# One exp per pair of attention units, and score banks regrouped in two pairs

## The edit

One activation takes the scores of both heads of a key block, 128x1024 over two neighbouring banks, and signals once. The score banks become 0 and 1 for even pairs, 2 and 3 for odd pairs; the products with V go to banks 4 and 5 (from 3 and 4), and the transposes of the mixed block to bank 5 (from 4). TensorE signals once per pair, behind its last matmul (of the mask, where there is one). ScalarE's exp of a pair stands at the even step, so the second unit's exp goes ahead of the recurrence's work of that step. The buffers of the exps keep their addresses.

```diff
--- before.py
+++ after.py
@@ -94,7 +94,6 @@
     if _t in MOD_AT:
         GEN.append(("mod", MOD_AT[_t]))
 
-S_BANK = [0, 1, 2, 5]
 BANK = {use: (k + 2) % 6 for k, use in enumerate(PRE)}
 BANK.update({use: 6 + k % 2 for k, use in enumerate(GEN)})
 BEFORE = {b: a for a, b in zip(PRE, PRE[6:])}
@@ -214,6 +213,8 @@
         RPS = [carve(XB, 58560 + 4096 * i, 2048, F32) for i in range(2)] + [carve(XA, 30720, 2048, F32), RD[:, 7, :].bitcast(F32)]
         PT = [carve(XB, 56512 + 1024 * i, 1024, BF16) for i in range(8)] + [carve(XA, 59904 + 1024 * i, 1024, BF16) for i in range(2)]
         PT += [RF[:, 1 + i // 4, :].bitcast(BF16)[:, (i % 4) * 512:(i % 4) * 512 + 512] for i in range(8)]
+        PT2 = [carve(XB, 56512 + 2048 * i, 2048, BF16) for i in range(4)] + [carve(XA, 59904, 2048, BF16)]
+        PT2 += [RF[:, 1 + i // 2, :].bitcast(BF16)[:, (i % 2) * 1024:(i % 2) * 1024 + 1024] for i in range(4)]
         wdn = XB[:, :].bitcast(BF16).rearrange("p (c n) -> p c n", c=32)
         RDH = [RD[:, 4 * i:4 * i + 4, :].rearrange("p a n -> p (a n)") for i in range(2)]
         A32 = carve(XA, 32768, 8192, BF16)
@@ -379,29 +380,28 @@
                 pe_before(pe, use)
                 pe.matmul(bank(BANK[use]), lhsT=gatew[:, (gi * 2 + dd) * 4 + c, :], rhs=XCB[c % 2][:, th * 512:(th + 1) * 512], start=True, stop=True).then_inc(gate_mm, 1)
 
-        def pe_S(pe, k):
-
-            if k >= 4:
-                pe.wait_ge(p_ok, k - 2)
-            if k == 38:
+        def pe_S(pe, j):
+
+            if j >= 2:
+                pe.wait_ge(p_ok, j - 1)
+            if j == 19:
                 pe.wait_ge(rp_out, 10)
-            m, col, slot, ctx = UNITS[k]
+            m, col, slot, ctx = UNITS[2 * j]
             i = m // 2
-            out = [bank(S_BANK[(k + g) % 4]).rearrange("p (c n) -> p c n", c=4) for g in range(2)]
+            out = [bank(2 * (j % 2) + g).rearrange("p (c n) -> p c n", c=4) for g in range(2)]
             for g in range(2):
                 ins = pe.matmul(out[g], lhsT=kT[g * 64:(g + 1) * 64, col:col + 128], rhs=qT[g * 64:(g + 1) * 64, :, i * 128:(i + 1) * 128], start=True, stop=slot is None)
-                if slot is None:
-                    ins.then_inc(s_ok, 1)
             if slot is not None:
                 mk = masks[:, (i % 2) * 2 + slot, :].unsqueeze(1).broadcast_to([128, 4, 128])
                 for g in range(2):
-                    pe.matmul(out[g], lhsT=ident[:], rhs=mk, start=False, stop=True).then_inc(s_ok, 1)
+                    ins = pe.matmul(out[g], lhsT=ident[:], rhs=mk, start=False, stop=True)
+            ins.then_inc(s_ok, 1)
 
         def pe_PV(pe, m, c):
 
             i, g = m // 2, m % 2
             if c == 0:
-                pe.wait_ge(p_ok, GROUP[m][-1] + 1)
+                pe.wait_ge(p_ok, GROUP[m][-1] // 2 + 1)
                 if m >= 2:
                     pe.wait_ge(mixa_ok, m - 1)
                 if m >= 3 and g == 1:
@@ -409,13 +409,13 @@
                     pe.wait_ge(mixc_ok, i)
             for k in GROUP[m]:
                 vb = UNITS[k][1] // 128
-                ins = pe.matmul(bank(3 + g)[:, c * 65:c * 65 + 65], lhsT=PT[k % NPT][:, c * 128:(c + 1) * 128], rhs=V[:, vb, g, :], start=k == GROUP[m][0], stop=k == GROUP[m][-1])
+                ins = pe.matmul(bank(4 + g)[:, c * 65:c * 65 + 65], lhsT=PT[k % NPT][:, c * 128:(c + 1) * 128], rhs=V[:, vb, g, :], start=k == GROUP[m][0], stop=k == GROUP[m][-1])
             ins.then_inc(pv_ok, 1)
 
         def pe_mixT(pe, i):
 
             pe.wait_ge(mixa_ok, 2 * i + 2)
-            bb = bank(4).bitcast(BF16)
+            bb = bank(5).bitcast(BF16)
             for c in range(4):
                 ins = pe.transpose(out=bb[:, c * 128:(c + 1) * 128], in_=MIXS[i % 2][:, c * 128:(c + 1) * 128], identity=ident[:])
             ins.then_inc(mixt_ok, 1)
@@ -503,7 +503,7 @@
             pe_S(pe, 0)
             for t in range(NSTEP):
                 if t % 2 == 0 and t + 2 < NU:
-                    pe_S(pe, t + 2)
+                    pe_S(pe, t // 2 + 1)
                 if t in PV_AT:
                     pe_PV(pe, *PV_AT[t])
                 if t in MIXT_AT:
@@ -523,7 +523,7 @@
                         pe_gemv(pe, MOD_AT[t], BANK[("mod", MOD_AT[t])])
                 if t == 79:
                     pe.wait_ge(d_wout, 16)
-                    pe.wait_ge(p_ok, NU)
+                    pe.wait_ge(p_ok, NU // 2)
                     pe.wait_ge(mixl_ok, 4)
                     pe.wait_ge(mixc_ok, 2)
                     pe_out(pe, 0)
@@ -584,12 +584,13 @@
                 ins.then_inc(g_mm, 1)
 
 
-        def act_exp(act, k):
-            m, col, slot, ctx = UNITS[k]
-            act.wait_ge(s_ok, k + 1)
-            if k >= NPT:
-                act.wait_ge(pv_ok, 4 * (UNITS[k - NPT][0] + 1))
-            act.activation(out=PT[k % NPT], in_=bank(S_BANK[k % 4]), func=AF.Exp, scale=0.125, bias=vcol(V_CTXB) if ctx else 0.0).then_inc(p_ok, 1)
+        def act_exp(act, j):
+
+            m, col, slot, ctx = UNITS[2 * j]
+            act.wait_ge(s_ok, j + 1)
+            if 2 * j >= NPT:
+                act.wait_ge(pv_ok, 4 * (UNITS[2 * j + 1 - NPT][0] + 1))
+            act.activation(out=PT2[j % (NPT // 2)], in_=PS[j % 2][:, :], func=AF.Exp, scale=0.125, bias=vcol(V_CTXB) if ctx else 0.0).then_inc(p_ok, 1)
 
         def act_lxcp(act, c, th):
             act.wait_ge(lx_mm, 2 * c + th + 1)
@@ -695,8 +696,8 @@
             act.activation(out=sinks[:], in_=sinks[:], func=AF.Exp).then_inc(sinke_ok, 1)
             act.wait_ge(rp_out, 6)
             for t in range(NSTEP):
-                if t < NU:
-                    act_exp(act, t)
+                if t < NU and t % 2 == 0:
+                    act_exp(act, t // 2)
                 if t == 80:
                     act_sq(act, 0)
 
@@ -782,11 +783,11 @@
         def dve_mixc(dve, i):
             dve.wait_ge(mixt_ok, i + 1)
             dve.wait_ge(gemv_ok, 2)
-            dve.tensor_copy(out=mixT[:, 0:4, i * 128:(i + 1) * 128], in_=bank(4).bitcast(BF16)[:, 0:512].rearrange("p (c n) -> p c n", c=4)).then_inc(mixc_ok, 1)
+            dve.tensor_copy(out=mixT[:, 0:4, i * 128:(i + 1) * 128], in_=bank(5).bitcast(BF16)[:, 0:512].rearrange("p (c n) -> p c n", c=4)).then_inc(mixc_ok, 1)
 
         def dve_norm(dve, m):
             i, g = m // 2, m % 2
-            o = bank(3 + g)[:, 0:260].rearrange("p (j n) -> p j n", j=4)
+            o = bank(4 + g)[:, 0:260].rearrange("p (j n) -> p j n", j=4)
             dve.wait_ge(pv_ok, 4 * m + 4)
             dve.tensor_tensor(out=DEN[:, g, :].unsqueeze(2), in0=o[:, :, 64:65], in1=sinks[:, 4 * g:4 * g + 4].unsqueeze(2), op=ALU.add).then_inc(den_ok, 1)
             dve.wait_ge(den_ok, m + 1)
```

## The program it belongs to

```python
h = rmsnorm(x, g_pre_mix) * (1.0 + scale1) + shift1
q, k, v, lx, lg = split(h @ w_in)
# attention, per block of 128 queries, 2 KV heads with 4 query heads each
s = einsum('bqkgd,bskd->bkgqs', qi, keys) * scale      # window blocks and 256 context keys
p = softmax(concat([s, sink]))                         # with one sink logit per head
attn = einsum('bkgqs,bskd->bqkgd', p, values)
# beside it: a gated linear recurrence over the sequence, forward and backward
hs_f, hs_b = lru_scan(a_f, u_f, h0_f), lru_scan(a_b, u_b, h0_b, reverse)
lru = (hs_f + hs_b) * gelu(lg)
x = x + gate1 * rmsnorm(concat([attn, lru]) @ w_out, g_post_mix)
h2 = rmsnorm(x, g_pre_mlp) * (1.0 + scale2) + shift2
y = x + gate2 * rmsnorm(square(relu(h2 @ w_up)) @ w_down, g_post_mlp)
```

## Baseline

| what | before |
|---|---|
| time, median of 3 | 484.33 us (484.12 to 485.8) |
| profiled execution, span of its slowest core | 483.4 us (476.4 to 483.4 over the cores) |
| mean granted TensorE clock, die 0 / die 1 | 0.927 / 0.928 |
| TensorE (PE) busy | 402.6 us, 83% of the span |
| ScalarE (ACT) busy | 211.6 us, 44% |
| VectorE (DVE) busy | 217.3 us, 45% |
| GpSimd (POOL) busy | 89.6 us, 19% |
| 120 to 200 us: PE, ACT, DVE busy | 58.1, 64.8, 57.9 us of 80 |

### Its profile

One profiled execution on the slowest core, in us unless ns is written; L12 is line 12 of the kernel. 1 busy time (PEld: TensorE's weight loads), 2 busy tenths in 40 slices (PEclk: granted clock), 3 DMA queues, 4 the chain that ended last, 5 costly groups with the idle time before them and its releaser, 6 DMA issues.

```text
span 483.4 us, 7019 instructions; the slowest of 8 cores (476.4 to 483.4 us)
## 1 busy us (share of the span) xinstructions
PE 402.6 (83%) x2403; PEld 200.6 (42%) x2403; DVE 217.3 (45%) x295; ACT 211.6 (44%) x396; POOL 89.6 (19%) x100
## 2 busy tenths in 40 slices
PE   0159498987677685889889999999998999999995
PEld 0146274432333332444445544444443444444442
DVE  0224175974685787946965444444441210122222
ACT  4544058665858979716774433333330111011111
POOL 0700046956615314120010001100000000000000
PEclk9977779999959658879999999999998999999999
DMA  7999999960399997069999804999802022222121
GB/s 176 245 174 177 199 171 202 204 107 1 41 157 181 230 187 122 1 98 237 239 179 207 176 1 66 155 163 171 144 1 88 7 81 88 87 87 88 46 85 43
DMA packets 14099, 61.78 MB, mean 128 GB/s; under 512 B 2384, under 2 KB 4976, under 8 KB 9456
## 3 DMA queue, kind: packets, MB, share of 16 engines
q0 software_dynamic: 5728, 35.88, 46.3%
q1 hardware_dynamic: 8336, 25.45, 16.8%
HBM read 87.75 MB, written 9.45 MB: 201 GB/s over the span
## 4 chain that ended last, share of the span: by engine, by line
PE 70%; DMA 13%; ACT 5%; DVE 5%; issue 4%; POOL 1%; SPq 0%; DVEq 0%; ACTq 0%; POOLq 0%
PE ps L581 23%; PE ps L566 23%; DMA XA<-w_kv_p 9%; PE ps L429 5%; PE ps L332 4%; PE ps L361 3%; DMA STG<-x_p 2%; DMA XA<-mod_w_p 2%; PE ps L392 2%; PE ps L477 2%; PE ps L412 2%; PE ps L398 1%; PE ps L441 1%; PE ps L380 1%; PE ps L288 1%
## 5 line engine op out<-in xcount | busy, mean ns | idle before, releaser
L581 PE MATMUL ps<-XB,XA 128*128 128x512 bf16 x512 | 112.4, 383 | 2.1 <-DVE XA L963 2.1
L581 PEld LDWEIGHTS ps<-XB,XA 128*128 128x128 bf16 x512 | 50.5, 99 | 63.9 <-issue 4.8
L963 DVE TENSOR_TENSOR XA<-STG 128x512 bf16<-128x512 f32 x64 | 44.2, 692 | 64.5 <-ACT STG L737 64.5
L737 ACT ACTIVATE STG<-ps 128x512 f32<-128x512 f32 x64 | 38.0, 598 | 69.5 <-PE ps L566 68.7
L566 PE MATMUL ps<-RC,RD 128*128 128x512 bf16 x256 | 55.6, 379 | 0.0
L973 DVE SCALAR_TENSOR_TENSOR STG<-ps,stat,RF 128x1024 f32<-128x1024 f32 x7 | 9.0, 1284 | 85.3 <-ACT stat L761 85.3
L757 ACT ACTIVATE STG<-ps 128x1024 bf16<-128x1024 f32 x7 | 7.2, 1025 | 89.7 <-PE ps L581 89.7
L566 PEld LDWEIGHTS ps<-RC,RD 128*128 128x128 bf16 x256 | 25.0, 98 | 30.2
L392 PE MATMUL ps<-XA,XB 64*128 64x512 bf16 x76 | 17.3, 458 | 18.8 <-ACT XB L592 9.0
L429 PE MATMUL ps<-XA,RD 128*128 128x512 bf16 x128 | 30.5, 397 | 0.9 <-DVE RD L785 0.6
L566 PE MATMUL ps<-RC,XA 128*128 128x512 bf16 x128 | 28.1, 379 | 1.7 <-DVE RC L874 1.7
(11 more groups left out here) (209 smaller groups left out, 614.4 us busy)
## 6 DMA issues: line engine op xcount, KB each, us to landing
XB<-w_down_p POOLq DMA_DIRECT2D x8, 1024.0 KB, 22.9
XA<-mod_w_p POOLq DMA_DIRECT2D x5, 1024.0 KB, 18.9
XB<-mod_w_p POOLq DMA_DIRECT2D x4, 1024.0 KB, 16.2
RD<-w_up_p POOLq DMA_DIRECT2D x4, 1024.0 KB, 18.7
STG<-x_scratch SPq DMA_DIRECT2D x8, 512.0 KB, 3.6
y<-STG SPq DMA_DIRECT2D x7, 512.0 KB, 2.6
RD<-mod_w_p POOLq DMA_DIRECT2D x3, 1024.0 KB, 30.9
STG<-x_p SPq DMA_DIRECT2D x1, 2048.0 KB, 12.0
```

What stands on the lines that cost most here:

```text
L581: ins = pe.matmul(PS[t % 4][:, hf * 512:(hf + 1) * 512], lhsT=actT[:, c, t * 128:(t + 1) * 128], rhs=wdn[:, c, hf * 512:(hf + 1) * 512], s ...
L737: act.activation(out=RL[n % 4], in_=bank(n % 4 if n < 12 else n % 8), func=AF.Relu).then_inc(f_relu, 1)
L963: dve.tensor_tensor(out=actT[:, c, th * 512:th * 512 + 512], in0=rl, in1=rl, op=ALU.mult).then_inc(f_act, 1)
```

## On the chip

The kernel now needs 0.86% more time.

The changed kernel takes 489.51 us (median of 4 runs, 488.18 to 490.35) against 484.29 us before on the same chip (4 runs). The ratio is put at 1.0086, with a 95% interval of 1.0061 to 1.0111; the quotient of the two medians is 1.0108. By either the loss is clear. Times and ratios in this document leave out four runs (506.1 to 544.15 us) in which cores of a die had a lower granted clock. The forecast was 481.5 us, range 477.0 to 486.0.

The account below looks back on a forecast made before the run. No engine was taken as full in attention and recurrence; a chain through TensorE, ScalarE, VectorE and a weight transfer bounds it. Half of 6 us saved after 139 us, less a little for later starts, gives 2.8 us net: 481.5 us, range 477.0 to 486.0.

Parts of the forecast that it names:

- What the change adds: First exp of each pair waits for both score matmuls, ending 180 to 260 ns later, perhaps ten times: 2 to 3 us.
- The strongest way to the other side: Late pair start and tanh behind a double exp delay last channels' scans 2 to 3 us: 487 us; slower by over 0.5%: 0.16.
- The second exp also goes ahead, so score banks come free sooner: In attention and recurrence, the second exp precedes the recurrence's work, freeing score banks sooner; no separate size given.
- Near 9 us of ScalarE's time: ScalarE exps joined: 22 plain pairs save 195 ns each, 16 context pairs 283 ns each: 4.3 plus 4.5 us.
- 2.8 us net: Whole kernel's gain: half of 6 us less ScalarE time after 139 us, with a little set against it for later starts.
- What comes before 139 us is mostly lost: Attention and recurrence before 139 us: savings mostly lost, since the chain waits there 10.7 us for a weight transfer.

## Looking back

### Why the prediction was wrong

**The main cause.** The kernel became slower by 0.86% (interval 0.61 to 1.11%; the medians are 489.51 us after and 484.29 us before) because the joint exp needs the buffers of both heads at once. With 18 unit buffers and 10 units to a block, five times per core it has to wait for the products with V of the odd head's old tile, which TensorE issues at that very step of the schedule. On core 5 ScalarE's idle time until these products rose from 2.7 to 9.9 us, and TensorE's wait for exps ahead of its score matmuls from 17.2 to 22.4 us. Three runs show it. The changed kernel with one more pair buffer is 0.88% faster than the kernel before (482.38 against 486.33 us), 1.7% away from the measured outcome; the same buffers without the change do nothing (0.9999); and the kernel before with only this coarser wait is 1.45% slower (493.90 us).

**"What the change adds": the step that failed.** The prediction listed one cost, the exp's later start behind both score matmuls, at 2 to 3 us. The wait that it left out, and so put at nothing, is the exp's wait for the buffer that it writes: 7.2 us more idle time of ScalarE on core 5, and a stage 4.5 us longer. That wait stood in the diff: the index went from `k - NPT` for each unit to `2 * j + 1 - NPT` for the pair. The profile before held the warning too, 2.7 us of ScalarE's idle time ahead of an exp until the products.

**The cost that it did list doesn't show.** It is ScalarE's idle time ahead of exps until score or mask matmuls, 7.7 us before (mean of the eight cores). With a tenth pair buffer the changed kernel has 9.9 us of it, but so has the kernel before with both exps of a pair at the even step and the same buffers, in which each exp still has its own signal. So no part of the rise is left for the single signal; a run with the later start alone was not made.

**"The strongest way to the other side": right in direction, wrong in mechanism.** It named a late start and tanh behind a double exp, and 487 us. The recurrence's last scans did start late, by 5.0 us, but the order by itself is not what does it: both exps issued at the even step, with single exps and buffers enough, lose nothing (483.35 against 486.61 us). Without buffers enough the same order loses 0.75% (490.37 against 486.33 us), and that is the reuse wait again, 8.0 us of it.

**"The second exp also goes ahead, so score banks come free sooner": right in direction, its size not shown.** With the reuse wait out of the way, the kernel with this order is 0.68% faster (interval 0.44 to 0.92%), some 3.3 us. But its stage of attention and recurrence is shorter by only 0.6 us than before, and by 0.2 us than with the buffers alone (table below). TensorE's wait for exps on core 5 is 15.3 us with this order, 16.5 us with the buffers alone and 17.2 us before.

**"Near 9 us of ScalarE's time": the term is too large.** The durations were right: 1020 to 1027 ns against the 1025 priced, 1114 against 1113. But the rows' durations of neighbouring activations overlap. Before the change, four plain exps of 128x512 in a row occupied 2.04 us (from 103.35 us on), not 4 times 0.61. The busy times of the exps add up to 44.8 us before (11.0 + 10.8 + 10.3 + 7.8 + 2.6 + 2.3) and 39.7 us after (10.1 + 9.9 + 8.8 + 6.7 + 2.2 + 2.0). The saving in the rows is 5.1 us, not 8.8. That still counts overlaps with other instructions; from start to next start it is an estimate of 3.3 us, 22 times 0.05 (the last section has the rows) and 16 times 0.14 (0.58 us for each of four context exps in a row before, 1.02 us for a wide one after). The Trainium skill, ScalarE: Activation LUTs, section What ACT_TABLE_LOAD costs, states both halves of this: 186 ns plus 0.833 ns an element, 93 ns more for a bias from a vector, and about 93 ns of overlap between activations that follow each other. By it an estimate for 512 elements is 613 ns and for 1024 is 1039 ns; this case's trace agrees within 21 ns (592 to 610 and 1020 to 1027), and roughly on the overlap (0.09 to 0.12 us).

**"2.8 us net": right in sign for the change without the wait, its size open.** The changed kernel with ten pair buffers gains 0.88% (interval 0.62 to 1.14%), about 4.3 us. The prediction counted only the stage, and there the mean of the eight cores is 1.4 us shorter (2.8 us on core 5). How much of it is the wider exp is not settled: with buffers enough the whole change gives 0.9912 and the order alone 0.9932, with intervals that overlap, so what the width gains less what its coarser waits cost is some 0.2%, and perhaps nothing.

**"What comes before 139 us is mostly lost": in line with the rows.** The weight transfer on the chain that ended last came to its end at 138.78 us before and at 139.65 us after, so nothing was gained up to there.

**The clock doesn't explain the loss, but it stands beside the gains.** By 193 us the lag of core 5 was its full 5.1 us, and from 139 to 195 us its granted clock was 0.74 before and 0.76 after; from 102 to 128 us it was 1.00 in both, that is at the higher level of 2.4 GHz. Behind the stage it differs from core to core, between 340 and 380 us above all. Core 5, before and then in the changed kernel with ten pair buffers (the number in front of the last two is the clock):

```profile
340.00:380.00 40.00, 37.95 (x169) 16.75 (x168) 10.39 (x15) 8.37 (x14) 0.00 (x0) 0.96 0.28 63
```

```profile
340.00:380.00 40.00, 38.10 (x178) 17.13 (x177) 10.69 (x14) 8.09 (x15) 0.00 (x0) 1.00 0.12 40
```

In the eight profiled executions, cores with 0.96 here took 274.1 to 275.7 us from the first matmul of the output projection to the end, and all others 271.1 to 273.6 us. The means of the eight cores in us, from one execution each:

| kernel | stage, first exp to output projection | from there to the end | cores with 0.96 |
|---|---|---|---|
| before | 104.7 | 273.9 | 3 |
| changed | 109.4 | 274.3 | 6 |
| before, with the pair's wait | 110.7 | 274.7 | 6 |
| before, with the pair's order | 109.1 | 274.0 | 4 |
| before, with 20 buffers | 104.3 | 273.6 | 4 |
| changed, with ten pair buffers | 103.3 | 272.0 | 0 |
| before, with the pair's order and 20 buffers | 104.1 | 272.2 | 0 |
| changed, exps one step later | 105.4 | 272.8 | 1 |

So the loss is in the stage (4.7 us with the change, 6.0 us with the wait alone), and so is its removal. But over half of what the two fast kernels gain on the kernel before lies behind the stage, in work that the change doesn't touch. Whether it comes from the edits, by way of the clock, stays open.

The Trainium skill, Perfetto Trace Analysis, section Optimizing Scalar/DVE Operations, says that larger operations raise throughput if the engine is saturated, and that breaking instructions up may let work complete sooner if they cause bubbles on other engines. ScalarE was busy 64.8 of 80 us between 120 and 200 us before the change, so neither case was plain. The size of the instructions didn't decide here: single exps with the pair's wait lose more (1.45%) than the wide exps do (0.86%). The same page, section Optimization Strategy, says that the same gap repeating on the engine that should be saturated can mean too little room for the next tile. The trace agrees in part: five gaps at the same place of five blocks, though of unequal length (1.44 to 2.73 us) and on an engine that wasn't full.

### What to carry to other kernels

When two operations are joined into one, join their waits on paper first: the joint one waits for the later of each pair, both for what it reads and for what it overwrites. For a ring of buffers, count in schedule steps how long each reuse comes behind the last reader; a slack of one step or more before can be none after, and then one more buffer (2 KB for each partition here) decides the sign of the change, and one step's delay takes the loss away. A small idle time until an instruction that reads the target buffer is a sign of such a ring at its limit, even where it costs little yet. And before a gain is put down to a change, look at whether it lies in the stage that was changed.

### What was not expected of the hardware

Durations of short activations can't be summed in these rows. Two that follow each other overlap in the rows by about 0.1 us: an exp of 128x512 that took 0.59 us was followed by the next instruction's start 0.48 us after its own, before the change. Joining two of them saved less than the difference of the durations says.

```profile
182.42 0.59 ACT L592 ACTIVATE RF<-ps 128x512 bf16<-128x512 f32 x1
182.90 1.25 ACT L622 ACTIVATE STG<-STG,vecs_s 128x1024 f32<-128x1024 f32 x1
```

After the change the wide exp of 1.01 us was followed 0.91 us after its start:

```profile
187.13 1.01 ACT L593 ACTIVATE RF<-ps 128x1024 bf16<-128x1024 f32 x1
188.04 0.69 ACT L616 ACTIVATE XB<-ps,vecs_s 128x512 f32<-128x512 f32 x1
```

By these a plain pair saves 2 times 0.48 less 0.91, about 0.05 us, where the durations of these rows promise 0.17 us.
